# Hybrid decoder step on eight cores: six units of the output product moved ahead of U's products, GpSimd's rs\*sz moved between the sample state products, half of a table moved to pass 0

### Which function is being tuned?

```python
def mixer_layer(x, ...):
    h = rmsnorm(x, norm_g)
    p = h @ w_in                                  # one projection, 11 groups
    qa, fa, ia, za, qb, kb, vb, zb, rb, uc, zc = split(p)
    o_a, s_hg_new  = gated_recurrence(silu(qa), k_a, ia, log_f, s_hg)   # HGRN2
    o_a = head_rmsnorm(o_a, hg_norm_g) * silu(za)
    o_b, s_gla_new = gated_recurrence(qb * dk**-0.5, kb, vb, log_g, s_gla)  # GLA
    o_b = head_rmsnorm(o_b, gla_norm_g) * silu(zb)
    y_c, re_new, im_new = s5_ssm(uc, A, B, C, D, log_dt, s_re, s_im)    # S5
    y_c = gelu(y_c)
    y_c = y_c * sigmoid(y_c @ w_glu + b_glu)
    o_c = y_c * silu(zc)
    return x + concat([o_a, o_b, o_c]) @ w_out, states
```

### What was edited?

On TensorE, output units 0 to 5 of the first tile come before U's products, units 6 and 7 behind them. On GpSimd, the copies of the states and rs\*sz of j = 0, 1 and 2 are put before, between and behind the two multiplies of a sample part (parts 1 and 3). On VectorE, the sum and cast of these parts go behind the three mixes and the first step of the gelu. The table C(0) is built by halves, the first in pass 0 and the second in pass 1, where both were before.

```diff
-        def pe_out(o, t):
-            if t == 0:
+        def pe_out(o, t, parts):
+            if parts[0][0] == 0 and t == 0:
...
-            for us in ((0, 6), (6, 8)) if t == 0 else ((0, 8),):
+            for us in parts:
...
-        def tables_C(l):
+        def tables_C(l, halves):
...
-            if l == 0:
+            if l == 0 and halves[0] == 0:
...
-            ts(tC[:, :, 0, :], CA, sgn, -1.0, ALU.mult, ALU.mult)
-            for hf in range(2):
+            if halves[0] == 0:
+                ts(tC[:, :, 0, :], CA, sgn, -1.0, ALU.mult, ALU.mult)
+            for hf in halves:
...
-        tables_C(1)
+        tables_C(1, (0, 1))
...
             if it == 1:
-                tables_C(0)
+                tables_C(0, (1,))
...
             if ina:
                 dve_mix(a, 0)
+            if inx:
+                dve_hT(x, 1)
+            if ina:
+                dve_mix(a, 1)
+            if 8 <= o < NB - 2:
+                dve_yfin(o)
+            if ina:
+                dve_mix(a, 2)
+            if 0 <= a < NB - 1:
+                dve_gelu(a)
             for j, sl in ((1, S5), (3, S6)):
                 if sl is not None:
                     dve_s_sum(sl, j)
                     dve_s_cast(sl, j)
-            if inx:
-                dve_hT(x, 1)
-            if ina:
-                dve_mix(a, 1)
-            if 8 <= o < NB - 2:
-                dve_yfin(o)
-            if ina:
-                dve_mix(a, 2)
             if 0 <= a < NB - 1:
-                dve_gelu(a)
                 dve_gelu2(a)
...
             if it == 0:
                 tables_B(0)
+                tables_C(0, (0,))
...
             if inb:
                 pool_dcp(b)
+            if ina:
+                pool_states0(a)
+            if ina:
+                pool_rz(a, 0)
             for j, sl in ((1, S5), (3, S6)):
                 if sl is not None:
-                    pool_s_mul(sl, j)
-            if ina:
-                pool_states0(a)
+                    pool_s_mulA(sl, j)
+            if ina:
+                pool_rz(a, 1)
+            for j, sl in ((1, S5), (3, S6)):
+                if sl is not None:
+                    pool_s_mulB(sl, j)
+            if ina:
+                pool_rz(a, 2)
             if S4 is not None:
                 pool_s_gF(S4)
                 pool_s_load(S4, 0)
-            if ina:
-                pool_rz(a)
...
             if ino:
                 pe_glu(o)
+            if 0 <= o < NB - 1:
+                pe_out(o, 0, ((0, 6),))
             if ina:
                 pe_U(a)
             if o == NB - 1:
                 pe_out_last(o)
             elif ino:
-                pe_out(o, 0)
+                pe_out(o, 0, ((6, 8),))
...
             if ino and o < NB - 1:
-                pe_out(o, 1)
+                pe_out(o, 1, ((0, 8),))
```

More of the change, by code:

```diff
@@ L1702, in pool_dcp, with pool_rz @@
                              ).then_inc(sm["dcp"], 1)
[L1704 to L1709, removed]
+        def pool_rz(a, j):
+            pool.wait_ge(sm["rs_rdy"], 3 * a + j + 1)
+            pool.wait_ge(*P.emptied("zz2", a))
+            rs3 = rs[:, j % 2, :].rearrange("p (u t) -> p u t", u=2)
+            pool.tensor_tensor(out=rs3, in0=rs3, in1=sz[:, j:j + 4:3, :], op=ALU.mult).then_inc(sm["rz_rdy"], 1)
         def pool_s_x(l):
@@ L1888, in pool_s_load, with pool_s_mulA @@
                                in_=scr_v[:, (h0 + i) * 64:(h0 + i + 1) * 64].partition_broadcast(w)).then_inc(sm["a_V"], 16)
-        def pool_s_mul(l, j):
+        def pool_s_mulA(l, j):
             n = 5 * l + j
@@ L1896, in pool_s_mul @@
             ca = j * 16 if j < 3 else 96 + (j - 3) * 16
-            ck = 48 + j * 16 if j < 3 else 128 + (j - 3) * 16
             s3_ = lambda t: t[0:r, :].rearrange("p (b v) -> p b v", b=16)
@@ L1900, in pool_s_mul, with pool_s_mulB @@
             pool.tensor_tensor(out=s3_(SA), in0=s3_(SA), in1=pf(sv[0:r, ca:ca + 16], 64), op=ALU.mult).then_inc(sm["a_m1"], 1)
+        def pool_s_mulB(l, j):
+            r = 128 if j < 4 else 64
+            ck = 48 + j * 16 if j < 3 else 128 + (j - 3) * 16
+            s3_ = lambda t: t[0:r, :].rearrange("p (b v) -> p b v", b=16)
             pool.wait_ge(sm["a_V"], 16 * (12 * l + NV[j]))
@@ L2207, in build @@
                 dve_mix(a, 0)
[L2208 to L2211, removed]
             if inx:
@@ L2221, in build @@
                 dve_gelu(a)
+            for j, sl in ((1, S5), (3, S6)):
+                if sl is not None:
+                    dve_s_sum(sl, j)
+                    dve_s_cast(sl, j)
+            if 0 <= a < NB - 1:
                 dve_gelu2(a)
```

### Where does the old version spend its time?

One profiled execution on the slowest core, in us unless ns is written; L12 is line 12 of the kernel. 1 busy time (PEld: TensorE's weight loads), 2 busy tenths in 40 slices (PEclk: granted clock), 3 DMA queues, 4 the chain that ended last, 5 costly groups with the idle time before them and its releaser, 6 DMA issues.

```text
span 928.0 us, 23904 instructions; the slowest of 8 cores (907.5 to 928.0 us)
## 1 busy us (share of the span) xinstructions
PE 774.2 (83%) x8246; PEld 523.3 (56%) x8246; DVE 584.4 (63%) x1157; ACT 491.6 (53%) x927; POOL 275.0 (30%) x382
## 2 busy tenths in 40 slices
PE   1572639999999698989899989999999988989685
PEld 0351426576675555657475757576766656575431
DVE  5873283655757384665748475757868676776655
ACT  4280355563736364544555566555747565755343
POOL 8400121222311344444121122123314354541320
PEclk9786668999989897989799999999979999998777
DMA  9996425363726443444576165222224336350302
GB/s 198 183 145 161 120 46 119 93 126 83 149 69 103 104 132 115 119 155 125 162 223 197 50 187 145 70 93 79 92 69 121 92 115 178 75 156 17 106 12 101
DMA packets 112996, 108.79 MB, mean 117 GB/s; under 512 B 78480, under 2 KB 87584, under 8 KB 112384
## 3 DMA queue, kind: packets, MB, share of 16 engines
q1 hardware_dynamic: 98944, 67.41, 25.0%
q0 software_dynamic: 10416, 33.28, 19.2%
q10 hardware_dynamic: 3520, 6.59, 2.2%
HBM read 94.47 MB, written 36.68 MB: 141 GB/s over the span
## 4 chain that ended last, share of the span: by engine, by line
PE 61%; DMA 13%; DVE 8%; issue 7%; SPq 4%; ACT 3%; POOL 3%; DVEq 0%; ACTq 0%; POOLq 0%
PE P_bank L381 44%; PE Q_bank L381 15%; DMA tb_B<-tB 4%; SPq L1131 2%; DMA scr_gs<-SB 2%; DMA scr_g<-g 2%; DMA kb_sb<-kb 1%; DVE attG L1410 1%; SPq L1139 1%; POOL rs L1709 1%; PE P_bank L433 1%; DVE xo L1527 1%; DMA scr_u<-up 1%; DMA s5p<-zca 1%; DMA SA<-st_ga 1%
## 5 line engine op out<-in xcount | busy, mean ns | idle before, releaser
L381 PE MATMUL P_bank<-hT,win 128*128 128x256 bf16 x2432 | 301.1, 282 | 12.2 <-DMA win<-w_in 6.4
L381 PEld LDWEIGHTS P_bank<-hT,win 128*128 128x128 bf16 x2432 | 238.2, 101 | 56.8 <-issue 15.7
L381 PE MATMUL P_bank<-wout,mixT 128*128 128x512 bf16 x512 | 130.0, 414 | 7.8 <-DVE mixT L1423 3.6
L381 PE MATMUL P_bank<-win,hT 128*128 128x512 bf16 (+1 forms) x512 | 103.3, 354 | 1.0 <-ACT vtok L1346 1.0
L381 PEld LDWEIGHTS P_bank<-wout,mixT 128*128 128x128 bf16 x512 | 51.1, 104 | 79.5 <-issue 34.2
L1709 POOL TENSOR_TENSOR rs<-rs,sz 128x512 f32<-128x512 f32 x48 | 61.2, 1280 | 71.0 <-ACT rs L1333 68.3
L1615 DVE SCALAR_TENSOR_TENSOR mixT<-Q_bank,pp,rs 128x256 bf16<-128x256 f32 x96 | 41.7, 478 | 57.8 <-POOL rs L1709 57.7
L1393 DVE TENSOR_TENSOR hT<-P_bank,pp 128x1024 bf16<-128x1024 bf16 x32 | 39.2, 1224 | 55.0 <-PE P_bank L433 54.9
L381 PEld LDWEIGHTS P_bank<-win,hT 128*128 128x128 bf16 x512 | 51.0, 103 | 37.8 <-issue 14.6
L1653 POOL CAST SbH<-S 128x192 bf16<-128x192 f32 x48 | 17.8, 371 | 159.4 <-DVE S L1453 159.4
L1682 POOL TENSOR_TENSOR zz<-zz,ga 128x512 f32<-128x512 f32 x16 | 18.8, 1176 | 151.7 <-DVE ga L1569 151.6
(11 more groups left out here) (299 smaller groups left out, 1525.3 us busy)
## 6 DMA issues: line engine op xcount, KB each, us to landing
xt<-xp SPq DMA_DIRECT2D x16, 512.0 KB, 7.8
xo<-xp SPq DMA_DIRECT2D x16, 512.0 KB, 4.8
y<-xo SPq DMA_DIRECT2D x16, 512.0 KB, 4.9
xt<-y SPq DMA_DIRECT2D x16, 512.0 KB, 3.7
xo<-y SPq DMA_DIRECT2D x14, 512.0 KB, 4.5
yp<-xo SPq DMA_DIRECT2D x14, 512.0 KB, 3.1
win<-w_in POOLq DMA_DIRECT2D x9, 512.0 KB, 18.0
win<-wb_in ACTq DMA_DIRECT2D x9, 512.0 KB, 5.7
```

Of the source, the lines that this page charges most:

```text
L381: return pe.matmul(out, lhsT=lhsT, rhs=rhs, start=start, stop=stop, skip_group_check=True)
```

### How long did it take before?

| | |
|---|---|
| time, median of 3 runs (range) | 929.77 us (926.55 to 930.1) |
| profiled execution: its time / span of core 7 | 929.01 us / 928.0 us |
| spans of the 8 cores | 907.5 to 928.0 us |
| TensorE busy | 774.2 us (83%) |
| VectorE / ScalarE / GpSimd busy | 584.4 / 491.6 / 275.0 us |
| GpSimd rs\*sz, L1709 | x48, 61.2 us busy, 68.3 us idle before it until ScalarE's rs |
| VectorE mixT, L1615 | x96, 41.7 us busy, 57.7 us idle before it until GpSimd's rs |
| TensorE output product | x512, 130.0 us busy, 414 ns of one |
| VectorE table steps, L783, 128x1024 | 1.23 us of one; 8.0 us between 117.5 and 125.8 us for C(0) |
| chain that ended last | TensorE 61%, DMA 13%, VectorE 8%, GpSimd 3% |

### Faster or slower?

Run time went up by 2.2%.

The kernel became slower: 950.91 us (median of 4 runs, 948.9 to 958.27) beside 929.93 us for the kernel before (926.55 to 934.33), a ratio of 1.0219 with a 95% interval of 1.0164 to 1.0275. All eight cores are slower: 938.4 to 951.2 us, where they had 907.5 to 928.0. In a few executions the cores of one die show a lower granted clock and are slower; the ratios and intervals of this document leave these out, the medians do not, so the two can differ by a microsecond.

What follows compares the result with a forecast made beforehand. The prediction took TensorE to bound the kernel (busy 774 of 928 us) and summed gains of 15 + 5 + 17 + 3 = 40 us, keeping 37: 893 us, 8 in 10 between 875 and 912.

Steps and rivals of the forecast that it cites:

- The waits that the change aimed at: TensorE's waits for the mix in sample passes (24.7 us in all) and ahead of U's products (1.3 us a pass).
- twelve matmuls ahead of U cover the wait: Passes with an output product: twelve matmuls cover U's wait in 15 passes, 1.2 us a pass, 17 us in all.
- VectorE gets U as late as before: Passes with an output product: U reaches VectorE no later, and VectorE waits 1.6 us less for the output banks.
- The clock: "nothing certain": Matmuls behind U's products (16 need 5.28 us, the second tile's 3.6): no certain gain from a higher clock.
- The sample passes: 15 us of waits and 5 us of clock: rs*sz of unit 0 ahead of sample products: 15 of 24.7 us of TensorE's waits, about 5 us for lower-clock matmuls.
- the prediction's strongest way to a slower kernel (940 us): Later stores and loads hold up zin and VectorE, U's later end the states: 8 passes lose more; slower 0.05.
- Half of the table, 3 us: Pass 1: 3.8 us of table work off VectorE into idle time of pass 0, costing at most 0.5 us; gain 3 us.

### Why was the prediction wrong?

The prediction was 893 us; the kernel took 950.9 us, beside 929.9 us before. The main cause is that the six output units moved ahead of U's products wait there for a PSUM bank that ScalarE still has to read: 30.2 us of new waits, with U's products shut in behind them.

- **The waits that the change aimed at.** That TensorE bounds the kernel and that these waits would go was right. The wait for the mix went from 24.7 to 3.6 us. The wait ahead of U's products, which the profile names ga, went from 10.7 to 0.6 us, and its other part, named attG, from 5.9 to 1.9 us; in the passes looked at both are waits for VectorE's masks.
- **The step that failed: "twelve matmuls ahead of U cover the wait", worth 17 us.** It took the twelve matmuls to be free to run at that point, without asking which PSUM bank each half goes to. The ring has three banks and is filled in the order z, glu, out00, out01, so the second half needs the bank of z, a small product for the gate. ScalarE frees it after glu's tanh (0.84 us), a table load (1.28 us) and z's two exponentials (0.84 us). Six matmuls run, TensorE stands still for 2.0 us in a plain pass, and U's products, which could have started 3.4 us earlier there, are shut in behind. In all TensorE waits 30.2 us for these exponentials, 14 times, where it had waited 1.3 us. This is the main cause of the outcome: TensorE's new order alone made the kernel before 33 us slower (a ratio of 1.0357 to 927.18 us), and with glu's products issued ahead of z's, which gives the second half another bank, the changed kernel took 919.08 us and not 950.9, with this wait gone. In place of the gain of 17 us the new order cost 33 us.
- **"VectorE gets U as late as before", and waits 1.6 us less for the output banks.** The first half is wrong: U's products started 5.3 us after glu's and not 1.9 us, and VectorE's state sums waited 37.3 us for them; with z's bank out of the way (glu issued ahead of z) this fell to 4.1 us. The second half came true and was no gain: VectorE's wait ahead of reading the output banks went from 7.2 to 0.0 us, but TensorE's wait for VectorE to free them rose from 5.6 to 21.6 us. That is not the bank of z: with glu ahead of z it was still 23.1 us. VectorE sums the states when U is done and reads the output banks only behind these sums, and with six units ahead of U just four matmuls (1.04 us) are left to pass that time, not sixteen (3.61 us).
- **The clock: "nothing certain".** Its part was larger than the sum allowed for, with the other sign. TensorE was busy for 785.4 us in the changed kernel and for 772.8 us in the same kernel with U's products put back ahead of all output units, for the same matmuls, at a mean granted clock of 0.884 and 0.895. These 12.6 us of slower matmuls and 21.8 us more of standing still make up the 34.4 us between the two spans (951.2 and 916.8 us). The mean of the six cores whose traces hold all 8246 matmuls says the same (782.6 and 769.3 us busy). With glu ahead of z, which takes away the waits for z's exponentials and keeps those for the output banks, it was 770.7 us, and the mean granted clock of the eight cores 0.903, beside 0.889 in the changed kernel and 0.900 with U's products first. So the extra busy time comes and goes with the 2 us waits for z's exponentials; how it splits over the passes was not followed.
- **The sample passes: 15 us of waits and 5 us of clock.** The mechanism was right and the size a little high: this part alone measured 927.18 to 913.47 us, a ratio of 0.984, so 10 to 19 us. The waits came out as forecast: the one for the mix fell from 24.7 to 4.8 us and 4.3 us came back for the cast of the sample state. The 5 us of clock are not settled: TensorE's busy time (mean of the six cores with complete traces) fell from 770.2 to 763.7 us with the sample order alone, but was 769.3 us in the changed kernel with U's products put back to the front, which has the same sample order. The later stores and loads, the prediction's strongest way to a slower kernel (940 us), lengthened a wait of VectorE's scan (37 for 26 us), and this part still gained: the loss came from another place.
- **Half of the table, 3 us.** VectorE's work in pass 1 did get shorter: from its first mask (111.30 before, 110.48 us after) to its gate scan (129.85 and 124.59 us) the changed kernel needs 4.4 us less. But TensorE's wait of 6.8 us, from which the gain was to come, is 6.8 us in both kernels, and no gain in time was seen: with the half moved the kernel had a ratio of 0.9869, without it 0.984, with intervals of about 0.006 and 0.005 on either side. Whether 3 us are there is left open; VectorE's first S5 operation alone starts anywhere between 96.0 and 107.5 us in these kernels.
- **What the prediction could have seen.** Even with the right bank the term of 17 us was not to be had. With glu ahead of z, from the last product ahead of both up to the recurrence's output, 15 passes took 213.9 us, and 219.6 us with U's products ahead of all output units (means of the cores); the first kernel was still not the faster one, 919.08 beside 915.38 us. The wait ahead of U turned into waits for the output banks (23.1 us in all). The prediction took the 1.6 us that VectorE would wait less for the output banks as a gain for TensorE, without following it to the next bank that TensorE needs.

### What carries over to other kernels?

When work is moved forward in an engine's stream, list for each piece everything that it waits for at its new place, the PSUM bank above all: in a ring the bank is set by the order of fills, and the reader to ask about is the one of the tile that many fills ago. A piece that can be held up should not be put ahead of one that is ready and that another engine is waiting for. Ask too how much work is left between the piece that starts another engine's work and the next bank which that engine must free. And a wait in an engine's list is worth something only if that next resource (here the output banks behind VectorE's states) would be there earlier as well.

### What did the runs show of the hardware?

The same eight matmuls of 512 columns take 3.59 us at the lower level of TensorE's clock (1.2 GHz) and 1.89 us at the upper (2.4 GHz). Here is the first of v's products in a plain pass, after, and the same kind of product further on in the pass:

```profile
605.84 3.59 PE L381 MATMUL P_bank<-win,hT 128*128 128x512 bf16 x8
...
612.80 1.89 PE L381 MATMUL P_bank<-win,hT 128*128 128x512 bf16 x8
```

In the kernel before, these eight (at 604.58 us) ran at the upper level. The granted clock between 600 and 610 us was 0.72 after and 1.00 before. What precedes the slow ones in the changed kernel is a gap of 2.04 us that ends at 589.7 us, matmuls of the lower level behind it, a gap of 0.51 us that ends at 600.2 us, and the small products of the recurrence. The kernel before has a slow stretch in this pass as well: after the gap of 1.46 us ahead of U its sixteen output matmuls at 588.70 us take 5.26 us. Over the whole stretch from 560 to 620 us the granted clock was 0.91 after and 0.97 before. On this core 11 of the 23 us of loss are busy time, which had not been expected.
